# Attention: the product of probabilities and values taken by groups of four query tiles, two tiles to PSUM partitions 0 to 63 and two to 64 to 127, in turn

## The chip, the cores and the metric

The kernel runs on one core of one Trainium2 chip, in one launch. The metric is device time in microseconds (us). Three runs of the kernel before gave 1808.92, 1810.15 and 1811.45 us; the median is 1810.15 us.

## The reference, cut to what matters

One step of a hybrid encoder: an input projection, an indexer that picks the best keys of each query, attention over them, a gated mixing unit, an output projection, attention over memory tokens and an MLP, for 1024 prompt tokens and 64 sample tokens. The change lies in the attention over the picked keys. There are 8 heads of 64 features; what the prompt part computes for each is

```
logits = einsum('bthd,btkhd->bthk', q, k_sel) * HEAD_DIM ** -0.5
logits = where(valid, logits, -inf)
probs  = softmax(logits)
out    = einsum('bthk,btkhd->bthd', probs, v_sel)
```

The kernel does it with a mask of 0 and -1e30 over all admissible keys in place of a gather. Query tile i (128 queries, i from 0 to 7) sees the keys of tiles 0 to i. A ninth tile holds the 64 sample queries with their 320 keys. Everything is float32.

## The kernel before, in words

`attend_heads` (L995) is one stage of the program, about 216 us long. A hardware loop runs four times (the value p); each round takes two heads, which have their features on partitions 0 to 63 and 64 to 127 of the stored tensors. Within a round the program is written out by hand: a unit u is one query tile of one head, u from 0 to 17, nine per head (i = u % 9, and i = 8 is the sample tile). Each engine has its own list:

- PE, step u (L1202): the logits of unit u (L1216, two matmuls for each half of the keys, `h_kh` and `h_kl`, into PSUM banks 0 to 3); then the output product of unit u - 3, where one is due (`output`, L1179); then the transposes of unit u - 2 (L1176), in banks 4 and 5.
- DVE: adds the mask and takes the maximum of unit u (L1147), negates it (L1151), then takes the reciprocal of the sum of unit u - 1 (L1157) and scales its probabilities (L1160).
- ACT: copies the transposes of unit u - 2 from PSUM into `h_pt` (`leave`, L1057), copies finished outputs into `cat` (`outputs`, L1073), then takes the exponential of unit u (L1103). In the first head of a round it also writes parts of the second head's keys and queries (L1090).
- POOL splits keys and queries of the next head and a tile of the output weights (L611 to L621, L1116, L1119).
- SP loads the values `h_v` and one tile of `w_o` at the start of each round (L1048 to L1053).

The engines wait for each other through counters that run over all rounds (`Loop`, L571): `qk_done` for logits, `masked` and `scaled` from DVE, `exp_done` and `tr_out` from ACT, `tr_done`, `pv_done` and `pv_out` for transposes, output products and their copies. The logits of unit u wait for `masked` of unit u - 2; the transposes wait for `scaled`.

The output product works with the 64 features of the head as the stationary side (`h_v`, one tile of 128 keys by 64 features) and the transposed probabilities `h_pt` as the moving side. Before the change it is done for pairs of query tiles: at i = 1, 3, 5 and 7, for the keys of tiles 0 to i, 256 queries at a time (the last key tile concerns only 128 of them). All results go to partitions 0 to 63: the pairs (0, 1) and (2, 3) to the two halves of bank 6, (4, 5) and (6, 7) to those of bank 7. ACT then copies a full bank, 64 x 512, after i = 3 and after i = 7. In the lists of a round, the four products and the sample's stand at steps 4, 6, 8, 10 and 11 of each head, counted from the head's own first step. The last steps of a round have no logits any more, and the next round starts with an empty pipeline.

Of the kernel before, what the change touches and what calls it, by code (L numbers as in the profile page):

```python
# [27 lines left out]
ACT = mybir.ActivationFunctionType  # L28
AX = mybir.AxisListType

P = 128
# [4 lines left out]
NP = SEQ // P  # L36
NT = NP + 1
HEADS, HD = 8, 64
# [956 lines left out]
def attend_heads(c, m, stacks):  # L995
# [6 lines left out]
    nc, ps, sem = c.nc, c.ps, c.sem  # L1002
    pts_out, gate = sem("h_pts_out"), stacks.gate
    kh, kl, qs, stack_hi, stack_lo = stacks.kh, stacks.kl, stacks.qs, stacks.hi, stacks.lo
    vs = m.put("h_v", [P, NP + 3, P])
    pt = m.put("h_pt", [P, NP, SEQ])
# [8 lines left out]
    uses = [sum(len(g) for g in groups[:i]) for i in range(NT + 1)]  # L1015
    PER = uses[NT]

    OUTS, LEAVES = NP // 2 + 1, 3
    qk_done, masked, nm_done, exp_done, rc_done, scaled = (Loop(sem("h_" + n), U) for n in ("qk_done", "masked", "nm_done", "exp_done", "rc_done", "scaled"))
    tr_done, tr_out = (Loop(sem("h_" + n), 2 * PER) for n in ("tr_done", "tr_out"))  # L1020
    pv_done = Loop(sem("h_pv_done"), 2 * OUTS)
# [16 lines left out]
    with nc.Block() as block:  # L1038
# [16 lines left out]
        @block.scalar  # L1055
        def _(act):
            def leave(p, u):  # L1057

                hh, i = u // NT, u % NT

                pv_done.wait(act, p, OUTS * (hh - 1) + i // 2 + 1)
                for n, blocks in enumerate(groups[i]):
                    q = turn(u) + n
                    b = 4 + q % 2
                    tr_done.wait(act, p, q + 1)
                    k = len(blocks)
                    if i < NP:
                        act.activation(pt[:, blocks[0]:blocks[0] + k, tok(i)], ps[:, b, 0:k * P].rearrange("p (k q) -> p k q", k=k), ACT.Copy).then_inc(tr_out.sem, 1)  # L1068
                    else:
                        act.activation(pts[:, 0:2, :], ps[:, b, 0:2 * DEC].rearrange("p (k q) -> p k q", k=2), ACT.Copy).then_inc(pts_out, 1)  # L1070
                        act.activation(pts[0:DEC, 2, :], ps[0:DEC, b, 2 * DEC:3 * DEC], ACT.Copy).then_inc(tr_out.sem, 1)

            def outputs(p, hh, x):  # L1073

                cat = c.cat[64 * hh:64 * hh + 64, bass.ds(p, 1), :].rearrange("a b n -> a (b n)")
                pv_done.wait(act, p, OUTS * hh + (2 * x + 2 if x < 2 else OUTS))
                if x < 2:
                    act.activation(cat[:, 512 * x:512 * x + 512], ps[0:HD, 6 + x, :], ACT.Copy).then_inc(pv_out.sem, 1)
                else:
                    act.activation(cat[:, SEQ:T], sample_out(hh), ACT.Copy).then_inc(pv_out.sem, 1)  # L1080

            with act.Fori(0, NG) as p:
                for u in range(U + 4):
                    if u in HI_AT:

                        if u == HI_AT[0]:
                            qk_done.wait(act, p, 0)

                            act.sem_inc(gate, 1)
                        stacks.make_hi(p, 1, HI_AT.index(u), lambda out, x: act.activation(out, x, ACT.Copy))  # L1090
                    if 2 <= u < U + 2:
                        leave(p, u - 2)
                    for hh in range(2):

                        for x, tile in enumerate((3, 7, 8)):
                            if u == NT * hh + tile + 4:
                                outputs(p, hh, x)
                    if u < U:
                        i = u % NT
                        r = rows_of(i)  # L1100
                        s = sm[0:r, u % 3, 0:LIM[i]]
                        nm_done.wait(act, p, u + 1)
                        act.activation(s, s, ACT.Exp, scale=HD ** -0.5, bias=nm[0:r, u % 3:u % 3 + 1],  # L1103
                                       accum_out=su[0:r, u % 3:u % 3 + 1]).then_inc(exp_done.sem, 1)
# [58 lines left out]
        def _(pe):  # L1163
# [15 lines left out]
            def output(p, u):  # L1179

                hh, i = u // NT, u % NT
                h = slice(64 * hh, 64 * hh + 64)

                tr_out.wait(pe, p, turn(u) + len(groups[i]))
                if i == NP:

                    for j in range(3):
                        k = P if j < 2 else DEC
                        last = pe.matmul(sample_out(hh), vs[0:k, NP + j, h], pts[0:k, j, :], start=(j == 0), stop=(j == 2))
                else:  # L1190
                    if i == 1:
                        v_in.wait(pe, p, 48)
                    if i % 4 == 1:

                        pv_out.wait(pe, p, LEAVES * (hh - 1) + i // 4 + 1)
                    for j in range(i + 1):
                        a, end = max(j, i - 1) * P, (i + 1) * P
                        last = pe.matmul(ps[0:HD, 6 + i // 4, a % 512:a % 512 + end - a], vs[:, j, h], pt[:, j, a:end], start=(j == 0), stop=(j == i))  # L1198
                last.then_inc(pv_done.sem, 1)

            with pe.Fori(0, NG) as p:
                for u in range(U + 3):  # L1202
                    if u < U:
# [12 lines left out]
                                last = pe.matmul(ps[0:r, 2 * (u % 2) + b, 0:n], qs[:, hh, tok(i)], keys[:, hh, k0 + b * n:k0 + b * n + n],  # L1216
                                                 start=(q == 0), stop=(q == 1))
                        last.then_inc(qk_done.sem, 1)
                    if u >= 3 and ((u - 3) % NT % 2 == 1 or (u - 3) % NT == NP):
                        output(p, u - 3)  # L1220
                    if 2 <= u < U + 2:
                        transposes(p, u - 2)
# [764 lines left out]
```

## Time and profile before

| what | value |
|---|---|
| median of three runs | 1810.15 us |
| the profiled execution, first to last instruction | 1815.0 us |
| the attention stage within it | 491.8 to 707.6 us |
| its four rounds | 54.8, 54.9, 56.4 and 49.7 us |
| PE busy in the stage | 173.3 us of 215.8 |
| DVE, ACT, POOL busy in the stage | 128.1, 129.0, 86.7 us |

The profiled execution has no time of its own beside its span; the span is 4.85 us longer than the median of the runs. Times in rows count from the start of the span. PE is the matmul engine, PEld its weight loads, which run beside the matmuls. A matmul on plain float32 data stands in the trace as two records (160 instructions of L1198 give 320 records), a transpose as one. Where rows merge neighbours, the count follows the x. "PEclk" is the clock that the throttle granted to PE as a share of 2.4 GHz: 1.00 is 2.4 GHz, 0.50 is 1.2 GHz, and what lies between is a mean over a stretch that had both.

### The profile page before, as it was taken

What the parts mean: (1) busy time and instruction counts of PE and PEld (TensorE: products, weight loads), DVE (VectorE), ACT (ScalarE), POOL (GpSimd) and SP (SyncE); (2) the same over time, 40 slices, a digit from 0 to 9 for tenths busy, and PEclk for the clock granted to TensorE, in tenths of its full rate; (3) what the DMA queues carried; (4) which work ended last, traced back from release to release, by engine and by line L of the source; (5) the groups of instructions that cost most, each with busy time, mean ns of one, the idle gap of its engine ahead of it and who ended that gap; (6) DMA issues with size and microseconds to landing.
All of it is one profiled execution on the core that took longest, in us unless ns stands there. A gap on an engine that the chain in (4) does not pass through costs nothing. (4 is left out here: it accounts for less than half of the span.)

```text
span 1815.0 us, 23495 instructions
## 1 busy us (share of the span) xinstructions
PE 1637.3 (90%) x8451; PEld 1405.0 (77%) x8451; DVE 986.3 (54%) x1674; ACT 541.3 (30%) x945; POOL 482.3 (27%) x335
## 2 busy tenths in 40 slices
PE   6988999984587787999899999999999999999996
PEld 5976999863455555878787988888888988888884
DVE  7249999999566555641457334443333334334438
ACT  5356212131355665322354311111111111111112
POOL 5123112035255432311202412212222212112116
PEclk9999999987698989999899999999999999999998
DMA  5123111120100002422204211011111111111106
GB/s 191 55 71 87 47 47 47 64 81 0 30 1 27 27 27 82 150 76 97 95 27 142 89 46 47 24 45 46 46 46 46 35 46 44 37 46 32 38 24 174
DMA packets 88186, 108.13 MB, mean 60 GB/s; under 512 B 6080, under 2 KB 65216, under 8 KB 88128
## 3 DMA queue, kind: packets, MB, share of 16 engines
q1 hardware_dynamic: 88128, 107.35, 19.6%
q8 instruction: 38, 0.62, 0.1%
q14 instruction: 20, 0.16, 0.0%
HBM read 88.05 MB, written 19.28 MB: 59 GB/s over the span
## 5 line engine op out<-in xcount | busy, mean ns | idle before, releaser
L151 POOL TENSOR_TENSOR w_lo_ring<-w_raw_ring,w_hi_ring 128x1024 fp32r<-128x1024 f32 (+1 forms) x97 | 235.2, 2436 | 821.7 <-ACT w_hi_ring L145 821.2
L1834 DVE TENSOR_TENSOR f_y<-f_y,ps 128x512 f32<-128x512 f32 (+1 forms) x288 | 195.7, 685 | 257.6 <-PE ps L196 257.6
L182 PE MATMUL ps<-hth,w_hi_ring 128*128 128x384 f32 (+2 forms) x1176 | 267.1, 330 | 4.3 <-PEq L1518 1.8
L182 PE MATMUL ps<-htl,w_hi_ring 128*128 128x384 f32 (+2 forms) x1176 | 265.9, 329 | 0.0
L182 PE MATMUL ps<-hth,w_lo_ring 128*128 128x384 f32 (+2 forms) x1176 | 265.7, 329 | 0.0
L196 PE MATMUL ps<-w_hi_ring,f_fh 128*128 128x512 f32 (+1 forms) x576 | 226.7, 394 | 18.8 <-DVE f_y L1834 18.8
L196 PE MATMUL ps<-w_hi_ring,f_fl 128*128 128x512 f32 (+1 forms) x576 | 224.8, 390 | 0.0
L196 PE MATMUL ps<-w_lo_ring,f_fh 128*128 128x512 f32 (+1 forms) x576 | 224.5, 390 | 0.0
L182 PEld LDWEIGHTS ps<-hth,w_hi_ring 128*128 128x128 f32 (+1 forms) x1176 | 202.7, 188 | 8.3 <-issue 5.3
L182 PEld LDWEIGHTS ps<-hth,w_lo_ring 128*128 128x128 f32 (+1 forms) x1176 | 202.4, 188 | 0.6
L182 PEld LDWEIGHTS ps<-htl,w_hi_ring 128*128 128x128 f32 (+1 forms) x1176 | 202.1, 188 | 0.6
L145 ACT ACTIVATE w_hi_ring<-w_raw_ring 128x1024 fp32r<-128x1024 f32 (+1 forms) x91 | 94.5, 1054 | 281.7 <-PE ps L196 265.1
L1820 DVE TENSOR_TENSOR f_sq<-f_relu 128x1088 f32<-128x1088 f32 x32 | 55.6, 1738 | 196.9 <-ACT f_relu L1791 196.9
L196 PEld LDWEIGHTS ps<-w_hi_ring,f_fh 128*128 128x128 f32 (+1 forms) x576 | 104.7, 182 | 51.8 <-DVE f_y L1834 27.4
L196 PEld LDWEIGHTS ps<-w_lo_ring,f_fh 128*128 128x128 f32 (+1 forms) x576 | 104.7, 182 | 26.5
L196 PEld LDWEIGHTS ps<-w_hi_ring,f_fl 128*128 128x128 f32 (+1 forms) x576 | 104.7, 182 | 24.8
L1791 ACT ACTIVATE f_relu<-ps 128x768 f32<-128x768 f32 x64 | 36.5, 623 | 281.5 <-PE ps L182 281.5
L922 DVE TENSOR_SCALAR_CACHE_REDUCE p_junk<-mask,p_cand 128x384 uint8<-128x384 f32 (+6 forms) x119 | 97.6, 884 | 6.8 <-DVE p_bits L947 6.8
L922 DVE TENSOR_SCALAR_CACHE_REDUCE p_high_junk<-p_high,p_cand 128x384 bf16<-128x384 bf16 (+6 forms) x105 | 86.1, 884 | 5.9 <-DVE p_bits L947 5.7
L1147 DVE CUSTOM_DVE_ANT_0 h_s<-ps,mask 128x128 f32<-128x128 f32 (+8 forms) x72 | 52.1, 723 | 63.6 <-PE ps L1216 61.9
L1198 PE MATMUL ps<-h_pt,h_v 128*64 128x256 f32 (+1 forms) x320 | 74.0, 381 | 11.6 <-ACT h_pt L1068 11.4
L1198 PEld LDWEIGHTS ps<-h_pt,h_v 128*64 128x64 f32 x320 | 43.4, 144 | 43.9 <-issue 15.1
(227 smaller groups left out, 2594.4 us busy)
## 6 DMA issues: line engine op xcount, KB each, us to landing
w_raw_ring<-in_w SPq DMA_DIRECT2D x64, 512.0 KB, 3.8
w_raw_ring<-in_w_in SPq DMA_DIRECT2D x24, 512.0 KB, 3.9
n_xin<-in_x_prompt SPq DMA_DIRECT2D x8, 512.0 KB, 5.8
w_raw_ring<-in_w_o SPq DMA_DIRECT2D x8, 512.0 KB, 4.3
oe_x<-in_x_prompt SPq DMA_DIRECT2D x8, 512.0 KB, 4.7
x<-oe_new SPq DMA_DIRECT2D x8, 512.0 KB, 5.1
me_x<-x SPq DMA_DIRECT2D x8, 512.0 KB, 4.2
x<-me_new SPq DMA_DIRECT2D x8, 512.0 KB, 4.9
```

The lines of the kernel that those rows point to most:

```text
L145: act.activation(self.hi[:, slot, 0:width], self.raw[:, g % 2, 0:width], ACT.Copy).then_inc(self.hi_done, 1)
L151: pool.tensor_tensor(self.lo[:, slot, 0:width], self.raw[:, g % 2, 0:width], self.hi[:, slot, 0:width].bitcast(F32), ALU.subtract).then_in ...
L182: last = pe.matmul(c.ps[0:width, bank + b, 0:size], part[:, slot, k * width:(k + 1) * width], x[:, k, o:o + size], start=(k == 0 and n == ...
L196: last = pe.matmul(out, x[k], w[k], start=(k == 0 and n == 0), stop=(k == len(xh) - 1 and n == 2))
L922: dve.tensor_scalar(out[0:sc.shape[0], j % 2, 0:sc.shape[1]], sc, col(cand, j).bitcast(F32), None, op, ALU.add, accum_out=col(count, j)).t ...
L1147: dve.tensor_tensor_reduce(out=s.rearrange("p (b n) -> p b n", b=n), in0=ps[0:r, 2 * (u % 2):2 * (u % 2) + n, 0:LIM[i] // n], in1=c.mask[0 ...
L1198: last = pe.matmul(ps[0:HD, 6 + i // 4, a % 512:a % 512 + end - a], vs[:, j, h], pt[:, j, a:end], start=(j == 0), stop=(j == i))
L1791: act.activation(dst, src, ACT.Relu).then_inc(relu_done, 1)
L1820: dve.tensor_tensor(sq[:, :], relu[:, :], relu[:, :], ALU.mult).then_inc(sq_done, 1)
L1834: dve.tensor_tensor(out, out, ps[0:r, u % 2, :], ALU.add).then_inc(y_added, 1)
```

## The change

Per head there are now three output products in place of five: at i = 3 for query tiles 0 to 3, at i = 7 for tiles 4 to 7, and the sample's. Within each, the key tiles j run from 0 to i, and for each j the program issues one matmul for the first two query tiles of the four (into partitions 0 to 63) and one for the other two (into partitions 64 to 127), both in columns 0 to 255 of bank 6 or 7. The first is left out where j is beyond its last query tile. Both use the same tile of values as the stationary side. The matmuls of a head are as many as before, of the same sizes; their order and their output partitions differ. ACT copies each group of four in two instructions of 64 x 256, one from either half of the partitions, where it had one of 64 x 512. The counts of `pv_done` and `pv_out` follow. The wait for the loaded values stands at i = 3 instead of i = 1, and PE waits for both copies of the same group of the head before.

```diff
-    OUTS, LEAVES = NP // 2 + 1, 3
+    QUADS = NP // 4
+    OUTS, LEAVES = QUADS + 1, 2 * QUADS + 1
...
-                pv_done.wait(act, p, OUTS * (hh - 1) + i // 2 + 1)
+                pv_done.wait(act, p, OUTS * (hh - 1) + i // 4 + 1)
...
-                pv_done.wait(act, p, OUTS * hh + (2 * x + 2 if x < 2 else OUTS))
-                if x < 2:
-                    act.activation(cat[:, 512 * x:512 * x + 512], ps[0:HD, 6 + x, :], ACT.Copy).then_inc(pv_out.sem, 1)
+                pv_done.wait(act, p, OUTS * hh + x + 1)
+                if x < QUADS:
+                    for a in range(2):
+                        act.activation(cat[:, 512 * x + 256 * a:512 * x + 256 * a + 256], ps[64 * a:64 * a + 64, 6 + x, 0:256], ACT.Copy).then_inc(pv_out.sem, 1)
...
-                    if i == 1:
+                    if i == 3:
                         v_in.wait(pe, p, 48)
-                    if i % 4 == 1:
-
-                        pv_out.wait(pe, p, LEAVES * (hh - 1) + i // 4 + 1)
+
+                    pv_out.wait(pe, p, LEAVES * (hh - 1) + 2 * (i // 4) + 2)
                     for j in range(i + 1):
-                        a, end = max(j, i - 1) * P, (i + 1) * P
-                        last = pe.matmul(ps[0:HD, 6 + i // 4, a % 512:a % 512 + end - a], vs[:, j, h], pt[:, j, a:end], start=(j == 0), stop=(j == i))
+                        for a, top in enumerate((i - 2, i)):
+                            if j <= top:
+                                o, end = max(j, top - 1) * P, (top + 1) * P
+                                n = 256 - (end - o)
+                                last = pe.matmul(ps[64 * a:64 * a + 64, 6 + i // 4, n:256], vs[:, j, h], pt[:, j, o:end], start=(j == 0), stop=(j == top))
...
-                    if u >= 3 and ((u - 3) % NT % 2 == 1 or (u - 3) % NT == NP):
+                    if u >= 3 and ((u - 3) % NT % 4 == 3 or (u - 3) % NT == NP):
                         output(p, u - 3)
```

How it moves the instructions of PE, at the three places that matter. In the listings, L1216 is the logits, L1198 the output product, L1176 the transposes; in the changed kernel these are L1220, L1202 and L1178.

The first place is step 4 of a head, between the logits of tile 4 and the transposes of tile 2. Before:

```order
L1216 MATMUL ps<-h_kl,h_qs 128x320
L578 REGISTER_ALU
L578 ISA
L578 REGISTER_ALU
L1198 MATMUL ps<-h_pt,h_v 64x256
L1198 MATMUL ps<-h_pt,h_v 64x128
L578 REGISTER_ALU
L1176 MATMUL ps<-ident,h_s 128x128 x3
```

Now:

```order
L1220 MATMUL ps<-h_kh,h_qs 128x320
L1220 MATMUL ps<-h_kl,h_qs 128x320
L578 REGISTER_ALU
L1178 MATMUL ps<-ident,h_s 128x128 x3
L578 REGISTER_ALU
```

The product of tiles 0 and 1 is gone from here; it stands two steps later, in the first half of the group of four.

The second place is step 8, between the logits of the sample tile and the transposes of tile 6. Before:

```order
L1216 MATMUL ps<-h_kl,h_qs 64x320
L578 REGISTER_ALU x2
L1198 MATMUL ps<-h_pt,h_v 64x256 x5
L1198 MATMUL ps<-h_pt,h_v 64x128
L578 REGISTER_ALU
L1176 MATMUL ps<-ident,h_s 128x128 x7
```

Now:

```order
L1220 MATMUL ps<-h_kl,h_qs 64x320
L578 REGISTER_ALU
L1178 MATMUL ps<-ident,h_s 128x128 x4
L578 REGISTER_ALU
L1178 MATMUL ps<-ident,h_s 128x128 x3
```

The product of tiles 4 and 5 is gone from here; the transposes of tile 6 follow the logits directly.

The third place is step 10, the output product of tile 7, which in a round's second head is the last long piece of work of the round. Before:

```order
L1216 MATMUL ps<-h_kl,h_qs 128x256
L578 REGISTER_ALU
L1198 MATMUL ps<-h_pt,h_v 64x256 x7
L1198 MATMUL ps<-h_pt,h_v 64x128
L578 REGISTER_ALU
L1176 MATMUL ps<-ident,h_s 128x64 x2
```

Now:

```order
L1220 MATMUL ps<-h_kl,h_qs 128x256
L578 REGISTER_ALU x2
L1202 MATMUL ps<-h_pt,h_v 64x256 x10
L1202 MATMUL ps<-h_pt,h_v 64x128
L1202 MATMUL ps<-h_pt,h_v 64x256 x2
L1202 MATMUL ps<-h_pt,h_v 64x128
L578 REGISTER_ALU
L1178 MATMUL ps<-ident,h_s 128x64 x2
```

Fourteen matmuls stand where eight stood: the first ten in turn to the lower and the upper half of the partitions, then the lower half's last (128 queries), and the upper half's last three. At step 6 (tile 3) it is six where four stood.

## Rows read from the trace of the kernel before

**Rows 1.** The page: span, then PE's busy time.
```profile
span 1815.0 us, 23495 instructions
PE 1637.3 (90%) x8451; PEld 1405.0 (77%) x8451; DVE 986.3 (54%) x1674; ACT 541.3 (30%) x945; POOL 482.3 (27%) x335
```

**Rows 2.** Rounds two to four: length, PE, PEld, DVE, ACT, POOL busy, PEclk, DMA.
```profile
546.60:601.50 54.90, 42.86 (x223) 29.22 (x222) 33.30 (x90) 32.37 (x74) 24.64 (x11) 0.91 0.08 22
601.50:657.90 56.40, 44.30 (x223) 29.88 (x222) 33.38 (x90) 32.38 (x74) 24.64 (x11) 0.88 0.07 22
657.90:707.60 49.70, 41.91 (x223) 28.83 (x222) 28.47 (x90) 32.50 (x75) 12.74 (x5) 0.93 0.08 24
```

**Rows 3.** Waits from 491 to 708 us: total us, times, longest.
```profile
DVE h_s L1147 <- PE ps L1216: 61.9, 28, 6.1
...
PE ps L1176 <- DVE h_s L1160: 25.4, 22, 1.6
```

**Rows 4.** Groups by shape, 491 to 708 us: busy, mean ns; idle before.
```profile
L1198 PE MATMUL ps<-h_pt,h_v 128*64 128x256 f32 x256 | 66.0, 402 | 11.6 <-ACT h_pt L1068 11.4
...
L1198 PEld LDWEIGHTS ps<-h_pt,h_v 128*64 128x64 f32 x320 | 43.4, 144 | 43.9 <-issue 15.1 <-ACT h_pt L1068 8.9 <-ACT cat L1080 1.0
...
L1078 ACT ACTIVATE cat<-ps 64x512 f32 x16 | 9.4, 589 | 0.2
...
L1068 ACT ACTIVATE h_pt<-ps 128x256 f32<-128x256 f32 x16 | 6.1, 383 | 2.7 <-PE ps L1176 2.6
```

**Rows 5.** Timeline of PE, third round: start, us, instructions, idle before.
```profile
608.56 1.54 PE L1198 MATMUL ps<-h_pt,h_v 128*64 128x256 f32 x4 [0.27 <-ACT h_pt L1068]
...
612.59 1.73 PE L1198 MATMUL ps<-h_pt,h_v 128*64 128x256 f32 x8
...
619.24 2.59 PE L1198 MATMUL ps<-h_pt,h_v 128*64 128x256 f32 x12 [0.53 <-ACT h_pt L1068]
621.75 0.98 PE L1176 MATMUL ps<-ident,h_s 128*128 128x128 f32 x7
...
623.10 1.09 PE L1176 MATMUL ps<-ident,h_s 128*128 128x128 f32 x8 [0.19 <-ACT h_pt L1068]
...
624.97 3.46 PE L1198 MATMUL ps<-h_pt,h_v 128*64 128x256 f32 x16 [0.54 <-ACT h_pt L1068]
...
629.22 0.70 PE L1189 MATMUL ps<-h_pts,h_v 128*64 128x64 f32 x6
...
635.32 0.54 PE L1176 MATMUL ps<-ident,h_s 128*128 128x128 f32 x3 [1.50 <-DVE h_s L1160]
...
640.53 3.25 PE L1198 MATMUL ps<-h_pt,h_v 128*64 128x256 f32 x8
...
647.26 2.58 PE L1198 MATMUL ps<-h_pt,h_v 128*64 128x256 f32 x12 [0.72 <-ACT h_pt L1068]
649.77 0.98 PE L1176 MATMUL ps<-ident,h_s 128*128 128x128 f32 x7
651.12 1.10 PE L1176 MATMUL ps<-ident,h_s 128*128 128x128 f32 x8 [0.36 <-ACT h_pt L1068]
```

**Rows 6.** Timeline of DVE, third round, the last row from the fourth.
```profile
611.56 0.96 DVE L1147 CUSTOM_DVE_ANT_0 h_s<-ps,mask 128x768 f32<-128x768 f32 x1 [1.37 <-PE ps L1216]
...
615.38 2.03 DVE L1160 TENSOR_SCALAR h_s<-h_s,h_rc 128x768 f32<-128x768 f32 x1
...
618.85 1.42 DVE L1160 TENSOR_SCALAR h_s<-h_s,h_rc 128x896 f32<-128x896 f32 x1
...
620.96 0.75 DVE L1160 TENSOR_SCALAR h_s<-h_s,h_rc 128x1024 f32<-128x1024 f32 x1
...
647.40 0.69 DVE L1160 TENSOR_SCALAR h_s<-h_s,h_rc 128x896 f32<-128x896 f32 x1
...
649.24 0.75 DVE L1160 TENSOR_SCALAR h_s<-h_s,h_rc 128x1024 f32<-128x1024 f32 x1
...
690.72 0.96 DVE L1147 CUSTOM_DVE_ANT_0 h_s<-ps,mask 128x768 f32<-128x768 f32 x1 [0.43 <-PE ps L1216]
```

## The prediction, before the changed kernel was run

> **What bounds the kernel now.** I read the page first, then the busy time by round, the waits of the stage, the groups by shape, and last the timelines of PE and DVE for one round. The page says that PE is busy for 90% of 1815.0 us [rows 1], but the change touches only the attention stage, so its worth is read there. By round [rows 2] PE is busy for 42.86 of 54.90 us and DVE for 33.30, so neither is full. The waits say why: DVE waits 61.9 us for logits of PE, and PE 25.4 us for scaled probabilities of DVE [rows 3]. The two take turns at being late, and work taken from PE helps only where DVE or the end of the round stands behind it. So I go through one round, burst by burst.
>
> The output products are bursts of 4, 8, 12 and 16 records at steps 4, 6, 8 and 10, lasting 0.86 (1.54 at the lower clock), 1.73, 2.59 and 3.46 us [rows 5] (for the first I take 0.86 as 1.73 less 4 records of 0.216). Four more long records cost 0.87 us (3.46 less 2.59), so a record costs 0.216 us of PE, although its own duration reads 402 ns and its weight load 144 ns [rows 4]: matmuls follow each other in a pipeline, and the loads are hidden. Per head the four bursts are 8.64 us at the full clock.
>
> **What the change does to PE.** Number and size of the matmuls stay. If nothing overlapped, PE would have the same work at fewer places. The question is whether a matmul to partitions 64 to 127 runs beside one to 0 to 63. Both use 64 columns of stationary data [rows 4], half of what the logits and transposes use. If they overlap fully, the half with more records sets the time: at tile 3 the upper half has 8 records and the lower 4, at tile 7 16 and 12. The bursts last as before, plus one record because the upper half starts one step behind: 1.73 + 0.22 = 1.95 us and 3.46 + 0.22 = 3.68 us. The bursts of steps 4 and 8, 0.86 + 2.59 = 3.45 us per head, vanish into the lower half. If nothing overlaps, step 6 lasts 1.73 + 0.86 = 2.59 us and step 10 lasts 3.46 + 2.59 = 6.05 us. These are the two ends. Nothing in this trace has matmuls to both halves in turn, so no row decides between them.
>
> What could stop an overlap is the weight loads, two per 0.216 us. The nearest row is the sample product: 6 records with 6 loads of at most 64 columns in 0.70 us, tail included, or at most 0.117 us each [rows 5]. Two such take at most 0.234 us, 0.018 more than the stream; over the 12 steps that both halves share at tile 7 this is at most 0.2 us a burst. I take the overlap as full, at the loads' lower end.
>
> The Trainium skill (TensorEngine Tiling (Array Packing), Key Properties) has tiles that load weights and multiply in parallel, but a drain whenever the tiling mode changes; alternating between two tiles of one mode is no change of mode. Against the change speaks TensorE: Matmul & The Clock Gate, section The mechanism: a weight load overlaps running matmuls only when its row group differs, and here both halves use the same rows. This trace already contradicts that for one tile, since 16 records with loads of 144 ns go at 0.216 us each [rows 4, 5]; for two column tiles no row shows it. Its section Measured speedup vs the span model has 2.38 times for three column tiles; an estimate from that ratio is 1.59 times for two, and the gain below would then be some 6 us smaller.
>
> **First head of a round.** Step 4: behind the burst (1.54 us) come the transposes of tile 2 and the logits of tile 5, for which DVE has been idle 1.37 us when it starts at 611.56 [rows 6]. Taking the burst away removes that idle time; ACT's exponentials between let about 1.0 us through. The next scale on DVE (2.03 us at 615.38) [rows 6] covers the 0.22 us added at step 6. Step 8: the transposes of tile 6 start at 621.75 [rows 5] though their data are ready at 618.85 + 1.42 = 620.27 [rows 6]; those of tile 7 at 623.10, ready at 620.96 + 0.75 = 621.71. Both are 1.4 to 1.5 us late because of the 2.59 us burst. When it goes, DVE's scale of tile 7 is what is late next, and 1.3 us come through. Step 10 gives back 0.2. The first head gains 1.0 + 1.3 - 0.2 = 2.1 us.
>
> **Second head.** Step 4: after the burst PE is idle for 1.50 us before the next transposes, waiting for DVE [rows 5], so its removal gives 0. In the fourth round DVE waits 0.43 us behind this burst [rows 6]: 0.4 there. Step 6: DVE waits behind it, so the extra record counts, at 1.2 GHz here (3.25 us for 8 records [rows 5]): -0.3. Step 8: the transposes of tile 6 start at 649.77, ready at 647.40 + 0.69 = 648.09; those of tile 7 at 651.12, ready at 649.24 + 0.75 = 649.99 [rows 5, 6]. The smaller lag, 1.1 us, less a little for ACT's copies between, is 1.0. Step 10 is followed by nothing but the sample: -0.2. The second head gains 0.5, in the fourth round 0.9.
>
> Sum of the order alone: 3 x (2.1 + 0.5) + (2.1 + 0.9) = 10.8 us.
>
> **ACT.** A copy of 64 x 512 costs 589 ns; the nearest row for 64 x 256 is 383 ns for 128 x 256 [rows 4]. Two are 766 ns: at most +0.18 us, at least nothing. Of the four outputs of a round one, at tile 3 of the second head, delays an exponential that DVE waits for: 4 x 0.18 = 0.7 us, which I take in full. The last copy of a round has ended before the sample's output is there.
>
> **Clock.** PE idles more between the bursts that stay. The granted clock already falls to 1.2 GHz in the middle of a round, a few us after PE's wait of 1.50 us for DVE [rows 5]. The price is in rows 2: the mean clock is 0.91 over 54.90 us (9.9 us at half) in the second round, and 0.88 over 56.40 (13.5 us) in the third, so 3.6 us more at half clock went with a round 1.5 us longer. Bounds: none more, 0; twice that in every round, 12 us. Or a gain, if other waits fall so that the clock stays up: up to 1.5 us a round. I take one such step in half the rounds, 3.0 us, since the vanished burst of step 8 stood between idle stretches.
>
> **The other edits.** The wait for the loaded values moves two steps later: 0, as no wait for it is seen. The waits on `pv_out` ask for copies of a head earlier, made nine steps before: 0. The waits on `pv_done` before ACT overwrites `h_pt` likewise: the group is done eight steps ahead. If that cover went, ACT's copies would hold the transposes of the next tile.
>
> Sum: -10.8 + 0.7 + 3.0 = -7.1 us. The profiled execution would have 1807.9 us in place of 1815.0; from the median of 1810.15 us I get 1803.0 us.
>
> **Rivals.**
> *No overlap.* The matmuls run one after the other at 0.216 us whatever their partitions. Then the first head gains 2.3 us up to step 10 and loses 2.59 there: -0.3. In the second head step 6 costs 0.86 to 1.7 us by the clock (take 1.2), step 8 gives 1.0, and step 10 costs 2.59 at the end of the round, where nothing covers it: -2.8 in all. Four rounds lose 12.4 us, plus 0.7 for ACT and less 3.0 for the clock, as a longer burst keeps PE busy: +10.1, or 1820.2 us. Between this and the forecast lie 10.8 + 12.4 = 23.2 us for 0.216 us more per shared pair, so it decides from the point where a pair takes over 0.31 us. For it: no row shows an overlap. Against it: half the array is idle in each record.
> *Half the gain.* Pairs cost 0.30 us. That is 0.084 more for each of 16 shared pairs a head (12 at tile 7, 4 at tile 3); in proportion to the 23.2 us above it takes 9.0 us back, and the sum is -10.8 + 9.0 + 0.7 and 0 to 3.0 for the clock: 1809 to 1812 us. A lower clock that lasts twice in every round (12 us) ends at the same place.
> *Loads in the way.* A load waits for the matmul of the other half, so each of the 40 records a head pays its 0.144 us [rows 4] on top of no overlap: 5.8 us a head, 46 us in all, some 1866 us. It needs alternation to undo the hiding that one half alone shows. The Trainium skill's sentence on row groups (TensorE: Matmul & The Clock Gate, The mechanism) would have it so.
>
> **How the numbers follow.** Full or nearly full overlap has 0.62 and gives 1797 to 1807 us: the clock from a gain of 3 us to a loss of 6.5, the loads at 0 to 0.2 us a burst. Half the gain has 0.15, no overlap 0.20 (1814 to 1824), loads in the way 0.03. I call 0.2%, 3.6 us, what can be told from no change. Faster 0.62; same 0.12 (most of half the gain); slower 0.26 (the last two and the rest). The range of 8 in 10 runs from 1796 to 1818: it has the first two cases and the better part of no overlap.
>
> **What would show it.** The burst at tile 7 (28 records) at 3.7 us for the full clock, that at tile 3 (12) at 1.95, with records of the two halves that start within one slot of each other. Transposes of tile 6 in the first head within 0.3 us of their scale. Rounds of 52 to 54 us, the fourth near 47. PE's mean clock in a round no lower than 0.85. The forecast is wrong if the tile-7 burst takes over 5 us, if the lower clock lasts over 15 us in a round, or if DVE's waits for logits stay at 62 us with PE's bursts shortened.

## The result, and the profile after

The changed kernel took 1819.11 us in the median of four runs (1817.35 to 1819.91), the kernel before 1810.02 us. The ratio is 1.005 with a 95% interval of 1.0036 to 1.0065: slower by 9 us. The forecast was 1803.0 us, in a range of 1796 to 1818 us, with a chance of 0.26 for slower. In all that follows, three executions (one of before_warm4 with 2734.52 us, two of the kernel before with 2133.32 and 8939.16 us) are left out of medians and ratios, because they lie far above all others of their kernels.

The loss is in the attention stage, which takes 224.5 us where it took 216.0. The two numbers come from one profiled execution each. Outside the stage, where the kernels are the same, the profiled execution of before was 5.3 us longer (1599.0 against 1593.7 us); in the sixteen traces of this case that part lies between 1591.3 and 1600.4 us. In each of the other fifteen the span is 1.7 or 1.8 us below the time of the same execution. By that the execution behind the 1815.0 us took some 1816.7 us, an estimate, 6.7 us above the median of its kernel. So the difference of the stages is known to a few us only. The page of the changed kernel [rows 1]:

```profile
span 1818.2 us, 23503 instructions
...
PE 1624.0 (89%) x8451; PEld 1400.1 (77%) x8451; DVE 991.8 (55%) x1674; ACT 545.8 (30%) x961; POOL 483.0 (27%) x335
```

Its four rounds, with the same columns as [rows 2] (length, PE, PEld, DVE, ACT and POOL busy, granted clock, DMA):

```profile
493.40:550.30 56.90, 42.20 (x223) 29.83 (x223) 37.01 (x90) 32.63 (x77) 24.74 (x11) 0.77 0.07 22
550.30:608.00 57.70, 42.77 (x222) 30.58 (x222) 34.60 (x90) 33.47 (x78) 24.75 (x11) 0.76 0.07 21
608.00:665.50 57.50, 42.50 (x220) 30.36 (x220) 34.42 (x90) 33.10 (x78) 24.75 (x11) 0.76 0.07 21
665.50:717.90 52.40, 40.52 (x228) 29.26 (x226) 30.52 (x90) 34.21 (x81) 12.74 (x5) 0.80 0.07 23
```

The clock column is the result: 0.76 to 0.80 where it was 0.88 to 0.93. A clock of 0.77 over 224.5 us is 103 us at 1.2 GHz, where 0.90 over 216.0 us was 43 us. Cut into slices of half a us, the stage has 14 stretches at the lower clock, most of them 6.5 to 7 us long, where it had 7; the second and the third round have four each, two per head. The mean clock of the whole program, which is on record for every execution and not for the profiled one alone, says the same: 0.945 to 0.951 in the four executions of the changed kernel, 0.961 to 0.964 as the median of the kernel before in each group of runs. Now the timeline of PE in the first round (start, length, instruction, count, idle time before), against [rows 5]:

```profile
503.99 1.74 PE L1202 MATMUL ps<-h_pt,h_v 128*64 128x256 f32 x12 [0.32 <-ACT h_pt L1069]
505.73 0.76 PE L1178 MATMUL ps<-ident,h_s 128*128 128x128 f32 x5
509.06 0.87 PE L1178 MATMUL ps<-ident,h_s 128*128 128x128 f32 x6 [1.65 <-DVE h_s L1162]
511.91 0.98 PE L1178 MATMUL ps<-ident,h_s 128*128 128x128 f32 x7 [1.69 <-DVE h_s L1162]
...
515.44 3.46 PE L1202 MATMUL ps<-h_pt,h_v 128*64 128x256 f32 x28 [0.57 <-ACT h_pt L1069]
...
523.62 0.69 PE L1178 MATMUL ps<-ident,h_s 128*128 128x128 f32 x2 [2.50 <-DVE h_s L1162]
526.97 0.90 PE L1178 MATMUL ps<-ident,h_s 128*128 128x128 f32 x3 [1.59 <-DVE h_s L1162]
...
543.59 5.13 PE L1202 MATMUL ps<-h_pt,h_v 128*64 128x256 f32 x28 [0.76 <-ACT h_pt L1069]
```

The overlap is complete. The 12 records at tile 3 take 1.74 us and the 28 at tile 7 take 3.46 us, as long as 8 and 16 took before; even the one record of offset is not there. Against [rows 6], DVE's scale of tile 6 and that of the sample tile:

```profile
510.37 1.41 DVE L1162 TENSOR_SCALAR h_s<-h_s,h_rc 128x896 f32<-128x896 f32 x1
...
514.34 1.47 DVE L1162 TENSOR_SCALAR h_s<-h_s,h_rc 64x320 f32<-64x320 f32 x1
```

The transposes of tile 6 start at 511.91, 0.13 us after its scale ends, where they were 1.5 us late. So the gain at step 8 came too. But PE now waits 1.69 us for DVE where the burst of 2.59 us had stood, shortly after a wait of 1.65 us that was there before (1.61 us in the third round). In the second head it waits 2.50 us ahead of the transposes of tile 1, 1.32 us in the third round before, and as long as before, 1.59 us, ahead of those of tile 2. The last burst of the round, behind which only the sample's work is left, takes 5.13 us instead of 3.46, and it is as slow in the other three rounds:

```profile
601.17 5.35 PE L1202 MATMUL ps<-h_pt,h_v 128*64 128x256 f32 x28 [0.76 <-ACT h_pt L1069]
...
659.08 5.41 PE L1202 MATMUL ps<-h_pt,h_v 128*64 128x256 f32 x28 [0.76 <-ACT h_pt L1069]
...
711.15 4.98 PE L1202 MATMUL ps<-h_pt,h_v 128*64 128x256 f32 x28 [0.76 <-ACT h_pt L1069]
```

The four together are 7.0 us over four times 3.46 us, most of the 8.5 us between the stages. Up to that burst the four rounds take only 1.9 us more than before in all: what the order gains there, the lower clock and DVE's longer scales (below) take back. The waits of the stage:

```profile
DVE h_s L1149 <- PE ps L1220: 64.6, 29, 9.4
...
PE ps L1178 <- DVE h_s L1162: 43.2, 33, 2.5
```

PE waits 43.2 us for DVE (25.4 before), as it should with less to do; but DVE waits as long for PE as before, 64.6 us against 61.9 [rows 3], with the longest wait 9.4 us instead of 6.1. What PE saved in shorter bursts did not reach DVE.

### The profile page after: what moved, and what is told of

The parts are those of the page before. It is cut to its first block and busy times, and to the rows that moved or that the text cites. A ratio compares the mean times of both kernels' runs of the same rounds, so it can differ in the third digit from the quotient of the medians.

```text
span 1818.2 us, 23503 instructions
## 1 busy us (share of the span) xinstructions
PE 1624.0 (89%) x8451; PEld 1400.1 (77%) x8451; DVE 991.8 (55%) x1674; ACT 545.8 (30%) x961; POOL 483.0 (27%) x335
## 5 line engine op out<-in xcount | busy, mean ns | idle before, releaser
L196 PE MATMUL ps<-w_lo_ring,f_fh 128*128 128x512 f32 (+1 forms) x576 | 224.5, 390 | 0.0
L1178 PE MATMUL ps<-ident,h_s 128*128 128x128 f32 (+2 forms) x312 | 62.6, 341 | 48.1 <-DVE h_s L1162 43.2
L1178 PEld LDWEIGHTS ps<-ident,h_s 128*128 128x128 f32 (+2 forms) x312 | 43.6, 172 | 67.4 <-issue 46.1
L1149 DVE CUSTOM_DVE_ANT_0 h_s<-ps,mask 128x128 f32<-128x128 f32 (+8 forms) x72 | 52.1, 723 | 65.8 <-PE ps L1220 64.6
```

Of the source, the lines that this page charges most:

```text
L196: last = pe.matmul(out, x[k], w[k], start=(k == 0 and n == 0), stop=(k == len(xh) - 1 and n == 2))
L1149: dve.tensor_tensor_reduce(out=s.rearrange("p (b n) -> p b n", b=n), in0=ps[0:r, 2 * (u % 2):2 * (u % 2) + n, 0:LIM[i] // n], in1=c.mask[0 ...
L1178: last = pe.transpose(ps[0:k, 4 + q % 2, x * r:(x + 1) * r], sm[0:r, u % 3, j * P:j * P + k], c.ident[0:r, 0:r])
```

## The experiments

Ratios are to the kernel before, run beside each on the same chip, with 95% intervals. "Stage" and "clock" are length and mean granted clock of the attention stage in one profiled execution of each. "Program clock" is the mean granted clock of the whole program, as the median over all executions. Single executions of one kernel differ by some us, with the stretches at the lower clock that they happen to have, so the times are read from medians. The kernel before had medians of 1807.9 to 1810.4 us in the groups of runs, so kernels of different groups are better compared by their ratios. The groups are omit to serial; warm4, warm2, pairs and pairs_warm4; fill8, fill4, pairs_again and pairs_omit; before_warm4 and pairs_warm_few.

| kernel | median us | ratio | stage us | clock | program clock |
|---|---|---|---|---|---|
| before | 1810.02 | 1 | 216.0 | 0.90 | 0.961 to 0.964 |
| changed | 1819.11 | 1.005 (1.0036 to 1.0065) | 224.5 | 0.77 | 0.948 |
| omit | 1820.43 | 1.008 (1.005 to 1.011) | 223.6 | 0.78 | 0.947 |
| twice | 1814.44 | 1.0035 (1.001 to 1.006) | 210.8 | 0.91 | 0.961 |
| fill | 1813.41 | 1.0034 (1.002 to 1.005) | 217.4 | 0.90 | 0.962 |
| serial | 1824.44 | 1.0105 (1.008 to 1.013) | 229.4 | 0.83 | 0.953 |
| warm4 | 1804.63 | 0.9985 (0.997 to 1.0004) | 213.5 | 0.96 | 0.971 |
| warm2 | 1809.42 | 1.0006 (0.9994 to 1.002) | 208.9 | 0.92 | 0.962 |
| fill8 | 1813.28 | 1.0016 (0.9997 to 1.0035) | 217.5 | 0.86 | 0.957 |
| fill4 | 1811.33 | 1.0006 (0.999 to 1.002) | 210.2 | 0.87 | 0.956 |
| before_warm4 | 1827.84 | 1.0096 (1.006 to 1.013) | 227.4 | 0.97 | 0.968 |
| pairs | 1791.32 | 0.9916 (0.989 to 0.994) | 194.7 | 0.85 | 0.956 |
| pairs_again | 1792.67 | 0.9895 (0.987 to 0.992) | 192.4 | 0.87 | 0.956 |
| pairs_omit | 1791.93 | 0.9884 (0.986 to 0.991) | 194.6 | 0.85 | 0.955 |
| pairs_warm4 | 1802.89 | 0.9963 (0.9946 to 0.998) | 204.2 | 0.96 | 0.969 |
| pairs_warm_few | 1789.42 | 0.989 (0.985 to 0.993) | 193.3 | 0.88 | 0.961 |

Theory A: the removed bursts leave PE idle, and the clock falls for that. Theory B: the clock falls because work done in two halves at once counts for less. Four kernels first.

**omit** keeps the changed order and computes the upper two query tiles of each group only; the outputs of the other two are left out.

```diff
                     for j in range(i + 1):
-                        for a, top in enumerate((i - 2, i)):
...
+                        a, end = max(j, i - 1) * P, (i + 1) * P
+                        last = pe.matmul(ps[0:HD, 6 + i // 4, a % 512:a % 512 + end - a], vs[:, j, h], pt[:, j, a:end], ...)
```

Expected: 

> The changed order with the work of the lower half left out: only the products of query tiles 2, 3, 6 and 7 are computed, to partitions 0 to 63, at steps 6 and 10, nothing in turn; the outputs of tiles 0, 1, 4 and 5 are not computed. PE's bursts are then as long as in the changed kernel, without any alternation. Theory A (the bursts taken away from steps 4 and 8 leave PE idle, and the granted clock falls for that): clock and time as the changed kernel, 1816 to 1820 us, about half of the attention stage at 1.2 GHz. Theory B (alternating halves is itself what the clock does not count as work): the clock stays as before, and the saving of the order shows: 1799 to 1803 us.

Its tile-7 bursts in the timeline of PE, in the first and the second head of the first round:

```profile
514.17 3.45 PE L1198 MATMUL ps<-h_pt,h_v 128*64 128x256 f32 x16 [0.47 <-ACT h_pt L1069]
...
540.79 5.08 PE L1198 MATMUL ps<-h_pt,h_v 128*64 128x256 f32 x16 [0.76 <-ACT h_pt L1069]
```

16 records take what 28 take in the changed kernel, at either clock (3.46 and 5.13 us). Clock and time are those of the changed kernel as well (the median is 0.4 us above A's range), with no alternation in the program. The row of its stage (columns as in [rows 2]):

```profile
491.20:714.80 223.60, 167.94 (x760) 118.56 (x760) 134.48 (x360) 130.42 (x296) 86.21 (x38) 0.78 0.07 22
```

So B is not what brings the clock down: it falls as far with nothing in turn.

**twice** and **fill** go the other way: one adds alternation and takes nothing away, the other puts the bursts back.

```diff
-                        last = pe.matmul(ps[0:HD, 6 + i // 4, ...], vs[:, j, h], pt[:, j, a:end], ...)
+                        for half in range(2):
+                            last = pe.matmul(ps[HD * half:HD * half + HD, 6 + i // 4, ...], vs[:, j, h], pt[:, j, a:end], ...)
```

Expected of twice: 

> The kernel before, with each output product computed twice, into the lower and the upper half in turn; bursts and places as before. Theory A: the second half hides beside the first, the bursts last as before within 0.1 us, the clock is that of before, 1809 to 1812 us. Theory B: more and longer stretches at 1.2 GHz than before, 1814 us or more. No overlap at all would double the bursts, 8.6 us a head, and give over 1850 us.

```diff
                         output(p, u - 3)
+                    if u >= 3 and (u - 3) % NT in (1, 5):
+                        again(p, u - 3)
```

`again` computes the product of tiles i - 1 and i once more, into columns that nothing reads.

Expected of fill: 

> The changed kernel with bursts of the old size back at steps 4 and 8, computed again into free columns of the banks and not used. PE's timeline is that of before, with overlap in the bursts of steps 6 and 10. Theory A: the clock goes back to about that of before, 0.90 in the stage, and the time to 1809 to 1812 us, though PE does more work than in the changed kernel. Theory B: clock as in the changed kernel and the filled bursts on top, 1824 to 1832 us.

The stage rows of twice, then of fill:

```profile
493.70:704.50 210.80, 170.80 (x1208) 119.58 (x1208) 127.07 (x360) 129.49 (x296) 87.04 (x38) 0.91 0.08 23
```

```profile
488.30:705.70 217.40, 173.34 (x1016) 119.24 (x1016) 132.06 (x360) 132.11 (x312) 86.40 (x38) 0.90 0.08 23
```

In twice, 32 records at tile 7 last 3.46 us, and the clock is 0.91. In fill the clock is back at 0.90 (0.962 over the whole program), with more work for PE than in the changed kernel. It is 7 us faster than omit, which ran beside it. Against the changed kernel it is 5.7 us by the medians, but 3 us by the ratios, whose intervals overlap. The medians of fill and twice are 1.4 and 2.4 us above the range that theory A gave. That of twice lies at the lower end of B's range (1814 us or more), and its ten executions have a median clock of 0.9605 where the kernel before beside them had 0.964; so twice by itself leaves room for a small effect of the second half. The other edits differ too: fill copies outputs in two instructions, twice loads more weights. What costs some 6 us against the kernel before in either is open; I did not separate it.

**serial** swaps the two loops in the changed kernel, so that all of the lower half's products stand before those of the upper.

```diff
-                    for j in range(i + 1):
-                        for a, top in enumerate((i - 2, i)):
-                            if j <= top:
+                    for a, top in enumerate((i - 2, i)):
+                        for j in range(top + 1):
```

Expected: 

> The changed kernel with the two halves one after the other, all products of the lower half, then all of the upper, not in turn. Theory A: no overlap but for the seam, the tile-7 burst at 6.0 us and the tile-3 burst at 2.6 us at the full clock, and a clock higher than in the changed kernel since PE is busy for longer; by the working of the no-overlap rival 1817 to 1823 us. If the order in turn were not needed for the overlap, the burst stays at 3.46 us and the time at 1819 us.

```profile
500.01 1.74 PE L1201 MATMUL ps<-h_pt,h_v 128*64 128x256 f32 x12 [0.41 <-ACT h_pt L1069]
511.47 5.23 PE L1201 MATMUL ps<-h_pt,h_v 128*64 128x256 f32 x28 [0.57 <-ACT h_pt L1069]
```

The time is 1.4 us above the expected range, and the bursts are not as expected. At tile 3, 4 records of the lower half and then 8 of the upper last 1.74 us, fully overlapped although not in turn; at tile 7 the burst is 5.23 us, not 6.05. So matmuls of the free half start before earlier ones of the busy half, but only a few of them. How far this reaches shows in stretches of 0.9 us of the tile-7 burst (busy us and records of PE and PEld, clock):

```profile
511.40:512.30 0.90, 0.83 (x4) 0.60 (x5) 1.00 0.00 0
512.30:513.20 0.90, 0.90 (x6) 0.55 (x5) 1.00 0.07 18
513.20:514.10 0.90, 0.90 (x9) 0.72 (x8) 1.00 0.00 0
514.10:515.00 0.90, 0.90 (x6) 0.55 (x4) 1.00 0.00 0
```

Records still running are counted again in the next stretch. The third stretch alone has more than its neighbours: there the last 4 of the lower half's 12 records run beside the first of the upper half. The starts of single records agree: the lower half's ninth starts at 513.246 us, the upper half's first at 513.252, and three more of the lower half start behind it. So the order in turn is what makes the overlap hold over a long burst.

Next, the clock was held up by work of no use, placed where PE waits anyway.

```diff
+                if u in (0, 1, 5, 6, 7, 10, 11, 12, 15, 16):
+                    for _ in range(4):
+                        pe.matmul(ps[:, 6 + int(3 <= i < 8), 256:384], c.ident[:], c.ident[:], start=True, stop=True)
                 scaled.wait(pe, p, u + 1)
```

Expected of warm4: 

> The changed kernel with four matmuls of no use (the identity by itself, 128 x 128, 8 records, some 0.9 us at the full clock) ahead of the transposes of ten of the 18 units of a round, those before which PE was idle for 0.9 us or more; they touch nothing else. Theory A (the clock falls for PE's idle time, and that is the whole loss): the clock of the stage rises from 0.77 to over 0.90, the stage shortens from 224.5 us to 205 to 212, and the kernel comes out at 1798 to 1806 us, the forecast of the order alone less what the extra matmuls delay. Rival (the loss is in the order of the instructions, waits behind the long bursts): the clock rises but the time stays at 1815 us or more.

Expected of warm2, with `range(2)`: 

> The same with two such matmuls (4 records, some 0.45 us) at each of the ten places. Theory A: less of the idle time is filled, so the clock ends between, 0.80 to 0.92, and the time at 1803 to 1815 us. Rival: 1815 us or more.

warm4 came out at 1804.63 us, 14.5 us under the changed kernel (12 us by the ratios), by adding 320 records to it. More work made the kernel faster, and what went with it is the clock: this is the experiment that shows that the lower clock is what cost the time. The stage, 213.5 us, is 1.5 us longer than expected. warm2 is between, as its smaller dose asks. The stage rows (columns as in [rows 2]) of warm4, then of warm2:

```profile
491.60:705.10 213.50, 174.60 (x1208) 137.64 (x1208) 139.04 (x360) 132.56 (x312) 86.13 (x38) 0.96 0.07 23
```

```profile
491.50:700.40 208.90, 161.29 (x1048) 126.09 (x1048) 141.81 (x360) 132.36 (x312) 87.10 (x38) 0.92 0.08 23
```

Which of the missing bursts brings the clock down? **fill8** and **fill4** put back one each.

```diff
-                    if u >= 3 and (u - 3) % NT in (1, 5):
+                    if u >= 3 and (u - 3) % NT == 5:     # fill8; == 1 in fill4
```

Expected of fill8: 

> The changed kernel with only the step-8 burst (12 records) back, computed again into free columns and not used. In the changed kernel each head has its stretch at 1.2 GHz around steps 7 to 9. Theory A, the lost burst of step 8 is what drops the clock: the stage's clock at 0.86 to 0.92, time 1811 to 1816 us. If the two missing bursts count alike: clock 0.80 to 0.85.

Expected of fill4: 

> The same with only the step-4 burst (4 records) back. Theory A: it is short and PE idles behind it anyway, so the clock stays at 0.76 to 0.80 and the time at 1817 to 1821 us. If the two count alike: clock 0.80 to 0.85, time 1813 to 1816 us.

Here my view of the clock fell short. I had the long burst of step 8 as its cause. But 4 records per head, 0.86 us, at step 4 lift the clock just as well, 0.87 against 0.86 (0.956 and 0.957 over the whole program), and the time comes down to 1811.3 us, below both ranges given for fill4. The clock doesn't follow the sum of PE's idle time either: fill4's PE is busy for less than the changed kernel's:

```profile
491.80:702.00 210.20, 157.43 (x920) 111.25 (x920) 134.59 (x360) 133.30 (x312) 87.38 (x38) 0.87 0.08 23
```

At a higher clock the same work is also fewer us, so busy time is no measure of it. In slices of half a us, the stage has 14 stretches at the lower clock in the changed kernel, 10 in fill4, 8 in fill8 and 7 in fill. That a short burst in the right place removes some of them is shown; what makes a place the right one is not.

What the order is worth by itself was then measured with the same extra matmuls in the kernel before.

Expected of before_warm4: 

> The kernel before with the four matmuls of no use ahead of the same ten transposes of a round as in warm4. Theory (the changed order with overlap is worth some 10 us at an equal clock, as forecast, and the clock took it away): the clock in the stage at 0.95 or more as in warm4, time 1810 to 1818 us, 6 to 13 us above warm4's 1804.6. Rival (the order is worth nothing even at the full clock): within 3 us of warm4, 1802 to 1808 us.

At an equal clock (0.97 and 0.96) and with the same extra matmuls the changed order is 20 us faster than the old one by the ratios, 1.0096 against 0.9985 (23 us by the medians). That is more than the forecast's 10.8, and before_warm4 lies 10 us above the range given. But the ten places were chosen from the waits of the changed kernel. In the old order the extra matmuls stand where PE has less waiting to hide them in (PE is busy for 197.0 of 227.4 us). That the loss is not in the order itself is shown, since warm4 has it too and is not slower than the kernel before; how much of the 20 us is the order's own gain is not.

Last, the overlap without the regrouping. **pairs** leaves all bursts at their old places and sends the first query tile of each pair to the lower half, the second to the upper, 128 queries at a time. As in the changed kernel, ACT copies each finished bank in two instructions, one from either half (that edit is not shown).

```diff
-                        a, end = max(j, i - 1) * P, (i + 1) * P
-                        last = pe.matmul(ps[0:HD, 6 + i // 4, a % 512:a % 512 + end - a], vs[:, j, h], pt[:, j, a:end], ...)
+                        for a, t in enumerate((i - 1, i)):
+                            if j <= t:
+                                o = P * (i // 2 % 2)
+                                last = pe.matmul(ps[HD * a:HD * a + HD, 6 + i // 4, o:o + P], vs[:, j, h], pt[:, j, tok(t)], ...)
```

Expected: 

> The kernel before with its products at its old places (steps 4, 6, 8 and 10) but split by query tile: the first tile of a pair to the lower half, the second to the upper, 128 queries each, in turn. If records of 128 queries overlap too, the bursts halve: 16 key and tile pairs at tile 7 in 1.9 us in place of 3.46. Theory A: PE is still less busy than in the changed kernel at steps 6 and 10, the clock in the stage at 0.75 to 0.85, time 1808 to 1820 us. Rival (what matters is where the bursts stand, not how busy PE is): clock about 0.90, time 1798 to 1804 us. If the weight loads bind, the bursts stay over 2.5 us.

It beats both kernels by far: 1791.32 us, 15 us under the kernel before by the ratio, and 19 us when it was run again. The ranges of both theories were too high. Its bursts in the first head of the first round:

```profile
496.61 1.12 PE L1202 MATMUL ps<-h_pt,h_v 128*64 128x128 f32 x6 [0.27 <-ACT h_pt L1068]
500.68 1.09 PE L1202 MATMUL ps<-h_pt,h_v 128*64 128x128 f32 x14
507.30 1.53 PE L1202 MATMUL ps<-h_pt,h_v 128*64 128x128 f32 x22 [0.53 <-ACT h_pt L1068]
511.99 1.97 PE L1202 MATMUL ps<-h_pt,h_v 128*64 128x128 f32 x30 [0.54 <-ACT h_pt L1068]
```

And its waits:

```profile
DVE h_s L1149 <- PE ps L1220: 38.1, 27, 4.8
PE ps L1178 <- DVE h_s L1162: 28.4, 30, 2.0
```

Eight records more take 0.44 us, so a record of the lower half and one of the upper, 128 queries each, cost 0.11 us together; their two weight loads don't bind even at this pace. The bursts add up to 5.3 us a head at the full clock (the first, 1.12 here at 1.2 GHz, is 0.66 in the second head), as good as in the changed kernel (1.74 + 3.46 = 5.2). But at that clock no burst is longer than 2 us, and no wait of PE for DVE is over 2.0. DVE's waits for PE fall from 61.9 to 38.1 us, and the clock is 0.85. pairs and the changed kernel differ in the place of the bursts and in the width of the matmuls; no run changes one without the other.

Expected of pairs_again: 

> The pairs by query tile once more, in five rounds, since it is the fastest kernel so far: a ratio of 0.989 to 0.994 to the kernel before, 1789 to 1797 us.

It came to 1792.67 us, with the ratio 0.9895. Three more on the same theme, first the lower half's work left out, and with it the outputs of the even query tiles:

```diff
-                            if j <= t:
+                            if a and j <= t:
```

Expected of pairs_omit: 

> The pairs by query tile with the work of the lower half left out: only the odd query tiles' products are computed, to partitions 64 to 127, nothing in turn; the outputs of the even tiles are not computed. Its timeline is that of the pairs if the lower half is free. Theory A: time within 3 us of the pairs (1791 us) and the same clock, 0.85. If the lower half's records and loads cost something (or the clock sees them): 3 to 8 us faster, or another clock.

```profile
489.50:684.10 194.60, 150.83 (x888) 116.58 (x888) 136.06 (x360) 132.89 (x312) 87.01 (x38) 0.85 0.08 25
```

```profile
489.90:684.60 194.70, 150.81 (x1144) 116.69 (x1144) 136.04 (x360) 132.90 (x312) 87.04 (x38) 0.85 0.08 25
```

The first row is pairs_omit, the second pairs. 256 records less, and stage, busy time and clock are the same (1791.93 us; 0.955 over the whole program, against 0.956): here the second half costs nothing, in time or in clock.

Expected of pairs_warm4 (the same extra matmuls as in warm4): 

> The pairs by query tile with the four matmuls of no use ahead of the same ten transposes. Theory A: clock over 0.88, time 1794 to 1804 us, below both kernels, as PE's bursts are the shortest of all. Rival: the time stays within 3 us of that of the pairs alone.

Expected of pairs_warm_few (three of them, ahead of units 10 and 11 only): 

> The pairs by query tile with three matmuls of no use (some 0.65 us) ahead of the transposes of two units of a round, the second and third of its second head, before which PE idles for 0.8 and 1.8 us and after which the clock falls. If they hold the clock up at the price of nothing: 1783 to 1790 us. If the stretch at 1.2 GHz only moves elsewhere: 1790 to 1796 us.

pairs_warm4 is 1802.89 us. The clock rises to 0.96, but PE, with 171.9 us busy instead of 150.8, delays more than the clock gives back: holding the clock up is no aim in itself. At the same clock and dose as warm4 its ratio is 0.9963 against 0.9985, with intervals that overlap, so the difference between pairs and the changed kernel is nearly gone. Whether the clock made that difference can't be read from this, since the ten places were chosen for the changed kernel and cost pairs more. pairs_warm_few, at 1789.42 us, lies in the range for a gain, but can't be told from pairs.

## Why the prediction was wrong

- **The cost of a burst under overlap: right.** 3.68 and 1.95 us were forecast, 3.46 and 1.74 measured. The record of offset that I added is not there, which is 0.2 us a burst in the kernel's favour.
- **The places where the gain comes through: right in kind, the sum open.** The transposes of tile 6 follow DVE's scale at once, and PE waits where it was late. Of the 2.3 us that the first head was to gain up to its tile-7 burst, 1.1 us came in the first round (the burst starts 22.0 us into the round, 23.1 before); in the other three, which have the lower clock in the first head, it starts as late as before, within 0.3 us. The 10.8 us were not measured by themselves. warm2, with the program clock of the kernel before and 160 records more, has its time too: 1809.42 against 1809.18 us.
- **The clock term: this is the step that failed.** I took 3.0 us, with 12 as the bound, from one comparison of two rounds: "I take one such step in half the rounds". In place of some 7 us more at 1.2 GHz there were 60 us more (103 against 43), 26 us in a round, with 14 stretches where there had been 7. Taking the forecast's other terms as they stand, what is left for this one is 9.1 + 10.8 - 0.7 = 19.2 us: 0.32 us per us at half clock, where the price from [rows 2] was 1.5 / 3.6 = 0.42. This is a remainder, not a measurement: it holds DVE's term below and whatever the 10.8 us were off. warm4 gives back 12 to 14.5 us of it. The price was of the right size and the amount eight times too small. I bounded it by what the kernel before had shown, though the change removes work at just the steps where PE already ran short of it. The right question would have been how little had to be missing for the next stretch to fall. fill4 shows that 0.86 us a head is enough to lift the stage from 0.77 to 0.87.
- **DVE's durations: a term that was not in the sum.** I held them fixed. DVE's scales take 67.6 us in all (the first row below) where they took 59.5, with the same instructions. Long ones run beside POOL: the sample tile's takes 1.47 us from 514.34 on, beside POOL's instruction of the second row, and 0.38 us in the second head, where POOL has nothing to do. Before, DVE came to it only when that instruction had ended, and it took 0.38 us in the first head too. That POOL is the reason was not tried. The wait of 2.50 us that opens the first additional stretch at 1.2 GHz is for such a scale, 2.66 us long where it took 1.50. Is DVE, then, what cost the time, and not the clock? The scales take 67.7 us in pairs, 66.3 in fill4 and 73.4 in warm2, and none of these is measurably slower than the kernel before. So they are not the main loss; what they cost within it is open.

```profile
L1162 DVE TENSOR_SCALAR h_s<-h_s,h_rc 128x128 f32<-128x128 f32 (+8 forms) x72 | 67.6, 939 | 2.6
...
512.94 2.69 POOL L1121 TENSOR_TENSOR w_lo_ring<-w_raw_ring,w_hi_ring 128x1024 f32 x1 [0.26 <-POOL w_hi_ring L1118]
```

- **ACT: right in size.** The copy of 64 x 256 is 378 ns; two back to back take 0.78 us against 0.59, and the bound was 0.18 us. What the four copies cost the kernel was not measured by itself.
- **The start of the sum.** The 1807.9 us for the profiled execution started from an execution that lay some 6.7 us above the median of its kernel (the estimate above). The 1803.0 us started from the median and is not touched by that.
- **The rivals.** The time agrees with "no overlap" (1820.2 us) to 1 us, and that rival is false: records overlap fully. The tile-7 burst of 28 records, named ahead as the sign, tells them apart at a glance, where the time alone would have misled. Of the three signs of a wrong forecast two came: over 15 us a round at the lower clock (26), and DVE's waits for logits at 62 us (64.6). The third, a tile-7 burst of over 5 us, is there at the lower clock only. "Half the gain" named the clock, but as a way to end at no change. No rival had the clock take clearly more than the order gives.

## What to carry to other kernels

Work taken off an engine that waits by turns is not only time saved. Here it was what filled the pauses of TensorE: the granted clock fell, and all that was left on TensorE slowed down. Where the clock column of the stretch already shows 1.2 GHz now and then, work out a second price, with such a stretch in every period; here it came twice per period. And try a faster way of computing first as a shorter burst in each old place, before merging bursts: the same overlap was 9 us slower merged, and 15 to 19 us faster in the old places.

## What the runs showed of the hardware

- Plain float32 matmuls with 64 stationary columns each, to partitions 0 to 63 and 64 to 127, run at full rate side by side: 32 records of 256 columns in 3.46 us (twice), 0.108 us each, and 0.055 us each at 128 columns. The Trainium skill has it that matmuls at different tile positions run concurrently in the same array (TensorE: Matmul & The Clock Gate, Part 3: Packing small matmuls — row/col tiling), which these runs confirm, with 28 records in the 3.46 us of 16; its sentence that weight loads overlap running matmuls only when the row group differs (The mechanism) does not hold here, since both halves use all rows and 32 loads beside 32 records add nothing to the 3.46 us.
- The overlap doesn't need strict alternation, but reaches only a few records ahead: 4 of the lower half's 12 in serial.
- In pairs and pairs_omit the granted clock is the same with two halves at work as with one: 0.85 in the stage of both, 0.956 and 0.955 over the whole program.
- Extra work of no use made one kernel 14.5 us faster (changed against warm4) and another 17 us slower (before against before_warm4, by the ratio), with the granted clock up in both. It paid only where TensorE was waiting anyway.
- A scale of the same 64 x 320 elements on DVE took 1.47 us beside a POOL instruction and 0.38 us without one.
